# Ten modulation pieces outside the ring, vectors fetched in two parts, and up projections with paired high and low halves

**Trace summary.** One profiled execution on the slowest core, in us unless ns is written; L12 is line 12 of the kernel. 1 busy time (PEld: TensorE's weight loads), 2 busy tenths in 40 slices (PEclk: granted clock), 3 DMA queues, 4 the chain that ended last, 5 costly groups with the idle time before them and its releaser, 6 DMA issues.

```text
span 837.0 us, 16006 instructions
## 1 busy us (share of the span) xinstructions
PE 821.6 (98%) x6776; PEld 807.2 (96%) x6776; DVE 602.6 (72%) x860; ACT 422.0 (50%) x558; POOL 37.8 (5%) x32
## 2 busy tenths in 40 slices
PE   6999999999999999999999999999999999999998
PEld 6889899999999999999999999999999999999998
DVE  5898989698898875666865587553787776577663
ACT  6747566627556344444764446564335534434330
POOL 3000000000000000000000000000000121111210
PEclk9999999999999999999999999999999999999999
DMA  8999758874536875554452534344535555455501
GB/s 310 386 369 348 281 181 291 313 269 174 211 128 245 317 258 188 175 202 152 156 197 101 201 106 166 134 152 157 196 110 199 202 202 195 169 190 195 180 21 51
DMA packets 25088, 169.01 MB, mean 202 GB/s; under 512 B 2880, under 2 KB 3136, under 8 KB 5184
## 3 DMA queue, kind: packets, MB, share of 16 engines
q1 hardware_dynamic: 24592, 167.78, 55.9%
q10 hardware_dynamic: 432, 0.30, 0.2%
HBM read 167.03 MB, written 1.05 MB: 201 GB/s over the span
## 4 chain that ended last, share of the span: by engine, by line
PE 84%; DVE 8%; DMA 4%; issue 1%; ACT 1%; SPq 0%; DVEq 0%; ACTq 0%
PE ps L1520 76%; PE ps L1582 3%; DVE raw L886 2%; DVE wlo L910 2%; DMA raw<-in_w_in 2%; DMA raw<-in_w_mem_kv 1%; DMA raw<-in_w_ada 1%; PE ps L1745 1%; ACT whi L426 1%; PE ps L1609 1%; PE ps L1774 1%; PE ps L1726 1%; PE ps L1725 1%; DVE probs L1082 0%; DVE x L1441 0%
## 5 line engine op out<-in xcount | busy, mean ns | idle before, releaser
L910 DVE TENSOR_TENSOR wlo<-raw,whi 128x2048 fp32r<-128x2048 f32 (+1 forms) x130 | 292.0, 2251 | 125.2 <-ACT whi L426 121.0
L426 ACT ACTIVATE whi<-raw 128x2048 fp32r<-128x2048 f32 (+2 forms) x139 | 250.7, 1810 | 122.7 <-PE ps L1520 110.1
L1520 PE MATMUL ps<-hhi,whi 128*128 128x256 f32 x888 | 255.6, 288 | 3.2 <-DVE wlo L910 3.2
L1520 PE MATMUL ps<-hlo,whi 128*128 128x256 f32 x888 | 251.1, 283 | 0.0
L1520 PE MATMUL ps<-hhi,wlo 128*128 128x256 f32 x888 | 251.1, 283 | 0.0
L1520 PEld LDWEIGHTS ps<-hhi,whi 128*128 128x128 f32 x888 | 170.1, 192 | 8.3 <-issue 4.3
L1520 PEld LDWEIGHTS ps<-hlo,whi 128*128 128x128 f32 x888 | 170.3, 192 | 0.1
L1520 PEld LDWEIGHTS ps<-hhi,wlo 128*128 128x128 f32 x888 | 170.1, 192 | 0.0
L1520 PE MATMUL ps<-ghi,whi 128*128 128x256 f32 x416 | 118.0, 284 | 0.0
L1520 PE MATMUL ps<-glo,whi 128*128 128x256 f32 x416 | 117.7, 283 | 0.0
L1520 PE MATMUL ps<-ghi,wlo 128*128 128x256 f32 x416 | 117.7, 283 | 0.0
(11 more groups left out here) (241 smaller groups left out, 1245.4 us busy)
## 6 DMA issues: line engine op xcount, KB each, us to landing
raw<-in_w_up SPq DMA_DIRECT2D x44, 1024.0 KB, 4.9
raw<-in_w_in SPq DMA_DIRECT2D x43, 1024.0 KB, 5.0
raw<-in_w_ada SPq DMA_DIRECT2D x24, 1024.0 KB, 6.9
raw<-in_w_down SPq DMA_DIRECT2D x22, 1024.0 KB, 4.9
raw<-in_branches SPq DMA_DIRECT2D x10, 1024.0 KB, 5.0
raw<-in_w_out SPq DMA_DIRECT2D x4, 1024.0 KB, 4.9
raw<-in_w_o SPq DMA_DIRECT2D x4, 1024.0 KB, 4.9
raw<-in_w_mem_kv SPq DMA_DIRECT2D x3, 1024.0 KB, 6.8
```

The source lines that it names most:

```text
L426: return nc.scalar.activation(dst, src, func, **kw)
L910: V.tensor_tensor(wlo[:, w % SPLIT, c:UNIT], raw[:, r % RAW, c:UNIT], f32(whi[:, w % SPLIT, c:UNIT]), ALU.subtract).then_inc(raw_done, 1)
L1520: ins = mm(out_, l, r, start=start and i == 0, stop=stop and i == 2, **kw)
```

**Timings so far.**

- time, median of 3 runs: 840.75 us (839.99 to 842.63)
- the profiled execution's own time: 838.93 us
- its span: 837.0 us
- TensorE matmul busy: 821.6 us, 98%, 6776 matmuls
- VectorE busy: 602.6 us, 72%
- ScalarE busy: 422.0 us, 50%
- GpSimd busy: 37.8 us, 5%
- granted TensorE clock, mean: 0.998 of full speed
- HBM read: 167.03 MB, 201 GB/s over the span

**Task.**

```python
def first_block(x, c, w_ada, b_ada, ...):
    cs = jax.nn.silu(c)
    mod = cs @ w_ada[l] + b_ada[l]                  # 1024 x 6144
    shift1, scale1, gate1, shift2, scale2, gate2 = jnp.split(mod, 6, axis=-1)
    h = _rmsnorm(x, norm1_g[l]) * (1.0 + scale1) + shift1
    proj = h @ w_in[l]
    # sliding window attention with sinks, and differential attention with lambdas
    x = x + gate1 * (merged @ w_out[l])
    h2 = _rmsnorm(x, norm2_g[l]) * (1.0 + scale2) + shift2
    x = x + gate2 * _conv_ffn(h2, w_up[l], conv_w[l], conv_b[l], w_down[l])   # gelu(conv(a)) * g
    return _rmsnorm(x, final_g)

def second_block(x, mem, ...):
    mem_n = rmsnorm(mem, g_mem)
    # short convolution, block attention, and attention over mem_n @ w_mem_kv, merged by gates
    x = x + merged @ w_o
    h2 = rmsnorm(x, g_ffn)
    a, b = jnp.split(h2 @ w_up, 2, axis=-1)
    a = causal_dwconv3(a, ffn_conv_w, ffn_conv_b)
    return x + (jax.nn.silu(a) * b) @ w_down
```

**Modification.** Three things change.

1. The first ten modulation pieces no longer take ring slots: they land in five side slots, laid over buffers that are used later (`x`, part of `yhi`, part of `proj`, `xt`, `xn`). The last two wait until x is normalised and turned. The waits that spaced out the first loads are gone.
2. The vectors come in two transfers: 16 columns (memory gain and c) first, the others later. Lambdas and sinks are replicated over the partitions by the host; the sinks are part of the vectors, and the lambdas are fetched after unit 1. VectorE's small preparations and the lambda products move behind.
3. From step 4 of the first feed-forward layer and step 3 of the second, the up projections are paired: high and low activations lie side by side, one matmul of 512 columns multiplies both by the high weights into the two halves of a bank, and the product with the low weights is added to the second half. ScalarE copies the second half out, VectorE adds the two. Value and gate then have one pair of banks each, without alternation. The second layer's loops over steps are unrolled.

The waits on a ring slot, here and in the rounding and splitting of weights, use `ring_slot` and `ring_landings` of the new ring order.

```diff
-VECTORS = [("b_ada", 48), ("norm1_g", 8), ("norm2_g", 8), ("final_g", 8), ("g_mix_2", 8), ("g_mem_2", 8),
-           ("g_ffn_2", 8), ("c", 8), ("diff_subln_g", 1), ("memq_gain_2", 1), ("memk_gain_2", 1),
+VECTORS = [("g_mem_2", 8), ("c", 8), ("b_ada", 48), ("norm1_g", 8), ("norm2_g", 8), ("final_g", 8), ("g_mix_2", 8),
+           ("g_ffn_2", 8), ("swa_sinks", 8), ("diff_subln_g", 1), ("memq_gain_2", 1), ("memk_gain_2", 1),
            ("moba_q_gain_2", 1), ("moba_k_gain_2", 1), ("b_gate_2", 24), ("conv_w_2", 12), ("conv_b_2", 4),
            ("conv_w", 66), ("conv_b", 22), ("ffn_conv_w_2", 66), ("ffn_conv_b_2", 22)]
+FIRST_VECTORS = 16
 COLUMN, NV = {}, 0
 for _name, _n in VECTORS:
...
+SIDE_SLOTS, SIDE_PIECES = 5, 10
+RING = [e for e in PLAN if e[0] == "w" or e[1] >= SIDE_PIECES]
+RING_OF = {e: q for q, e in enumerate(RING)}
...
+FIRST_PAIRED = (4, 3)
+PAIRED_A, PAIRED_G = ((0, 1), (2, 3)), ((2, 3), (0, 1))
...
+def ring_slot(entry):
+
+    return RING_OF[entry] % RAW
+
+
+def ring_landings(entry):
+
+    q = RING_OF[entry]
+    return q // RAW + (1 if q % RAW else 0)
...
+        side_x, _ = place("side_x", [P, 2, D], F32, at=x_at)
+        side_y, _ = place("side_y", [P, 2, 12 * S], F32, at=y_at)
+        side_proj, _ = place("side_proj", [P, 2, D], F32, at=proj_at + 8 * S * 4)
...
+        hhi, hlo = h_two[:, 0], h_two[:, 1]
+        ghi, glo = g_two[:, 0], g_two[:, 1]
+
+        def paired(f, j):
+            return j >= FIRST_PAIRED[f]
+
+        def half_of(banks, low):
+            return ps[:, banks[0]:banks[0] + 2, S * low:S * low + S]
...
+        side_slots = [side_x[:, :, :], side_y[:, :, 8 * S:12 * S], side_proj[:, :, :], xt[:, :, :], xn[:, :, :]]
...
-                if r >= RAW:
-                    sp.wait_ge(raw_done, it * BODY + (r - RAW + 1))
-                dst = raw[:, r % RAW:r % RAW + 1, :] if len(src.shape) == 3 else raw[:, r % RAW, :]
-                sp.dma_start(dst, src).then_inc(landed[r % RAW], 16)
+                q = RING_OF[PLAN[r]]
+                if q >= RAW:
+                    sp.wait_ge(raw_done, it * BODY + (RAW_OF[RING[q - RAW]] + 1))
+                dst = raw[:, q % RAW:q % RAW + 1, :] if len(src.shape) == 3 else raw[:, q % RAW, :]
+                sp.dma_start(dst, src).then_inc(landed[q % RAW], 16)
+
+            def load_beside(a):
+
+                i = a % SIDE_SLOTS
+                if a >= SIDE_SLOTS:
+                    sp.wait_ge(raw_done, RAW_OF["ada", a - SIDE_SLOTS] + 1)
+                elif i == 3:
+                    sp.wait_ge(sem("xn_ready"), NT)
+                elif i == 4:
+                    sp.wait_ge(sem("x_turned"), 1)
...
-                if r == 1:
-                    sp.wait_ge(sem("first_landed1"), 32)
                 if r == 2:
-                    sp.wait_ge(sem("first_landed2"), 32)
+                    sp.dma_start(vec[:, FIRST_VECTORS:NV], t["vectors"][:, FIRST_VECTORS:NV]).then_inc(sem("vec_landed"), 16)
+                    sp.dma_start(lam_in[:, :, :].rearrange("p a b -> p (a b)"), t["diff_lambda"])\
+                        .then_inc(sem("lam_landed"), 16)
                 if r == 3:
-                    sp.wait_ge(sem("first_landed3"), 32)
                     sp.dma_start(xt[:, :, :], t["x_rows"].rearrange("(a p) b -> p a b", p=P)).then_inc(sem("xt_landed"), 16)
-                    sp.wait_ge(landed[1], 16)
-                if r == 4:
-                    sp.wait_ge(landed[2], 16)
-                if r == 5:
-                    sp.wait_ge(sem("xt_landed"), 16)
 ...
+                if kind == "ada" and n < SIDE_PIECES:
+                    load_beside(n)
...
-            act.dma_start(vec[:, :], t["vectors"]).then_inc(sem("vec_landed"), 16)
+            act.dma_start(vec[:, 0:FIRST_VECTORS], t["vectors"][:, 0:FIRST_VECTORS]).then_inc(sem("first_vec_landed"), 16)
             act.wait_ge(sem("const_made"), MADE_EPS)
             copy(small[:, 164:165], eps, ACT.Sigmoid)
-            act.dma_start(lam_in[:, :, :].rearrange("p a b -> p (a b)"),
-                          t["diff_lambda"].rearrange("o a b -> o (a b)").to_broadcast([P, 4 * HD]))\
-                .then_inc(sem("lam_landed"), 16)
-            act.dma_start(sinks, t["swa_sinks"].to_broadcast([P, 8])).then_inc(sem("sinks_landed"), 16)
...
+                    if paired(f, j):
+                        act.wait_ge(gemm_done, it * BODY + (w0 + c + 1))
+                        act.wait_ge(sem(f"a_ready{f}"), it * STEPS + j)
+                        copy(a_low[:, :, :], half_of(PAIRED_A[f], 1)).then_inc(sem(f"a_low{f}"), 1)
+                        return
...
+                def gate_low(j, it=0):
+                    if paired(f, j):
+                        act.wait_ge(gemm_done, it * BODY + (w0 + 3 * j + 1))
+                        act.wait_ge(sem(f"glu_done{f}"), it * STEPS + j)
+                        copy(g_low[:, :, :], half_of(PAIRED_G[f], 1)).then_inc(sem(f"g_low{f}"), 1)
...
+                if a < SIDE_PIECES:
+                    dve.wait_ge(side_landed[a % SIDE_SLOTS], 16 * (a // SIDE_SLOTS + 1))
+                else:
+                    slot = ring_slot(("ada", a))
+                    dve.wait_ge(landed[slot], 16 * ring_landings(("ada", a)))
...
-            dve.wait_ge(sem("vec_landed"), 16)
-            V.tensor_scalar(gdiff, col("diff_subln_g"), 1.0 - LAM_INIT, None, ALU.mult)
-
-            V.tensor_scalar(gmoba, col("moba_q_gain_2"), col("moba_k_gain_2"), HD ** -0.5, ALU.mult, ALU.mult)
-            V.tensor_scalar(gmem, col("memq_gain_2"), col("memk_gain_2"), P ** -0.5, ALU.mult, ALU.mult)
-            V.tensor_scalar(half_bg, col("b_gate_2", n=24), 0.5, None, ALU.mult)
-            V.tensor_tensor(fgm, col("final_g", n=8), col("g_mix_2", n=8), ALU.mult).then_inc(sem("fgm_made"), 1)
+            dve.wait_ge(sem("first_vec_landed"), 16)
...
+            dve.wait_ge(sem("vec_landed"), 16)
+            V.tensor_scalar(gdiff, col("diff_subln_g"), 1.0 - LAM_INIT, None, ALU.mult)
+
+            V.tensor_scalar(gmoba, col("moba_q_gain_2"), col("moba_k_gain_2"), HD ** -0.5, ALU.mult, ALU.mult)
+            V.tensor_scalar(gmem, col("memq_gain_2"), col("memk_gain_2"), P ** -0.5, ALU.mult, ALU.mult)
+            V.tensor_scalar(half_bg, col("b_gate_2", n=24), 0.5, None, ALU.mult)
+            V.tensor_tensor(fgm, col("final_g", n=8), col("g_mix_2", n=8), ALU.mult).then_inc(sem("fgm_made"), 1)
+            split_low(MEMKV + 1, fold=False)
+            split_low(MEMKV + 2, fold=False)
...
+                        first = FIRST_PAIRED[f]
+                        inner = fa[:, b, :, 2:S + 2]
+                        dve.wait_ge(sem(f"a_low{f}"), it * STEPS + (j + 1 - first))
+                        ins = V.tensor_tensor(inner, half_of(PAIRED_A[f], 0), a_low[:, :, :], ALU.add)
+                        if f:
+                            ins.then_inc(sem("a_summed"), 1)
+                            dve.wait_ge(sem("a_summed"), it * STEPS + (j + 1 - first))
+                            ins = V.tensor_tensor(inner, inner, spread_r[:, :].unsqueeze(1).to_broadcast([P, 2, S]), ALU.mult)
+                        ins.then_inc(sem(f"a_ready{f}"), 1)
+                    elif f:
...
+                    elif paired(f, j):
+                        n = it * STEPS + (j + 1 - FIRST_PAIRED[f])
+                        dve.wait_ge(sem(f"g_low{f}"), n)
+                        V.tensor_tensor(pair(fp[:, b, :]), half_of(PAIRED_G[f], 0), g_low[:, :, :], ALU.add)\
+                            .then_inc(sem(f"g_summed{f}"), 1)
+                        dve.wait_ge(sem(f"g_summed{f}"), n)
+                        V.tensor_tensor(fp[:, b, :], fp[:, b, :], fg[:, b, :], ALU.mult).then_inc(sem(f"glu_done{f}"), 1)
...
+            def paired_channels(w, banks, two):
+
+                for i in range(2):
+                    for kt in range(KT):
+                        mm(ps[:, banks[i], :], wt(whi, w, kt, P * i, P, 256), two[:, :, kt, :], start=kt == 0, stop=False,
+                           skip_group_check=True)
+                        ins = mm(ps[:, banks[i], S:2 * S], wt(wlo, w, kt, P * i, P, 256), two[:, 0, kt, :], start=False,
+                                 stop=kt == KT - 1, skip_group_check=True)
+                ins.then_inc(gemm_done, 1)
...
+                    if paired(f, j):
+                        pe.wait_ge(sem(f"a_ready{f}" if kind == "a" else f"glu_done{f}"), it * STEPS + j)
+                        paired_channels(w, PAIRED_A[f] if kind == "a" else PAIRED_G[f], (h_two, g_two)[f])
+                        return
...
-                if f == 0:
-                    for c, (kind, j) in enumerate(FFN_MIDDLE):
-                        slot(len(FFN_HEAD) + c, kind, j)
-                else:
-                    with act.Fori(0, FFN_LOOPS) as it:
-                        for c, (kind, j) in enumerate(FFN_BODY):
-                            slot(len(FFN_HEAD) + c, kind, j, it)
+                for c, (kind, j) in enumerate(FFN_MIDDLE):
```

(37 more changed lines are left out.)

32 lines of the change are left out of this document (12 added, 20 removed).

**Effect.** Run time stayed within half a per cent, down by 0.43%.

| | before | after |
|---|---|---|
| time, median (9 runs each) | 839.99 us (838.24 to 842.63) | 836.92 us (834.63 to 837.24) |
| ratio, 95% interval | | 0.9957 (0.9943 to 0.9971) |
| profiled execution, its span | 838.93, 837.0 us | 837.24, 835.4 us |
| matmuls in the profile | 6776 | 6296 |
| PE busy | 821.6 us, 98% | 820.5 us, 98% |

A ratio of 0.9957 is 3.6 us of 839.99; its interval is 2.4 to 4.8 us, and the two medians differ by 3.1 us. The forecast was 8.3 us. The 480 matmuls are gone, and PE is about as busy as it was. In all rows PE is TensorE's matmuls, PEld its loads of weights, DVE VectorE, ACT ScalarE and POOL GpSimd.

The account below looks back on a forecast made before the run. The prediction took TensorE, 98% busy, to bound the kernel: 840.75 us less 5.6 for the left-out matmuls and 2.7 for the opening gives 832.4 us, range 825.5 to 838.

Parts of the forecast that it names:

- copies and sums that were put at nothing: Paired up projections: per three-unit step (17 us), two VectorE passes of 0.69 us and two ScalarE copies, all off TensorE.
- TensorE bounds the layers, so what it saves counts in full: Up projections: TensorE busy all 20.00 us of 20, so work taken from it there shortens the kernel directly.
- About 11.6 ns goes on each instruction beside its columns: Up projections: a 256-column matmul starts every 118.3 ns, its columns alone take 106.7 ns.
- 480 matmuls at 11.6 ns each, 5.6 us: Paired up projections, 14 units in the first block and 16 in the second: 16 matmuls fewer per unit save 5.6 us.
- The upside: Paired up projections: if the second load of the high weights sets the pitch, up to twice 5.6 us is saved.
- Each buffer has one whole unit to be emptied in, so I expect no new wait: Paired up projections: 48 matmuls, 5.7 us of TensorE work, to empty each buffer; VectorE busy 12.5 of 20 us.
- 2 to 4 us in the opening; I take 2.7: Opening: ten pieces outside the ring and earlier small vectors win back 2 to 4 us of TensorE's idle time, 2.7 taken.
- 10.2 us of idle time: Opening, TensorE idle: 5.5 us in the first 10, 1.6 from 10 to 20, 2.5 from 40 to 50, 0.6 from 50 to 60.
- The two late side slots holding up the load queue: Opening: slots waiting for x hold weights back some 10 us, opening loses 9 us, whole about 844 us; slower by over 0.3%: 0.08.

**Why the kernel gained 3.6 us and not the 8.3 us forecast.**

The change of width between matmuls took back half of what each left-out matmul was to save: 6.6 ns came of each in place of the 11.6 ns forecast, 3.2 us in place of 5.6. The rest of the miss is an opening that gained 1.1 to 1.5 us in place of 2.7, and 1.2 us for copies and sums that were put at nothing. At equal clock (the traced span times the granted clock, in the mean over runs) the way from the kernel before to the kernel after has three measured parts: the new opening with nothing paired takes 1.1 us less; the copies, sums and banks of the pairs, still with three matmuls each, take 1.2 us more; leaving out the 480 matmuls in 30 units takes 3.3 us less. That makes 3.1 us, beside 3.6 us (2.4 to 4.8) by the ratio of the times.

- **TensorE bounds the layers, so what it saves counts in full: right.** With the pair issued as three matmuls again and all else kept, each unit took 5.76 us in place of 5.655, and the kernel 839.22 us in place of 836.92.
- **"About 11.6 ns goes on each instruction beside its columns": the right mechanism, mis-read.** It came from 169 matmuls in 20 us. Such a count includes matmuls that were already running at the window's edge; the starts in the timeline are 120.0 ns apart, and the columns alone are 106.7, so the cost is 13.3 ns. Appended streams of one width confirm a nearly fixed cost: 120.0 ns for 256 columns, 173.4 for 384, 227 to 228 for 512, which is 13.3 to 14.5 ns over the columns.
- **"480 matmuls at 11.6 ns each, 5.6 us": the step that failed.** It measured 3.2 us, 6.6 ns for each matmul left out. The saved instruction is worth 13.3 ns only if the two that remain cost what they cost in streams of their own, 226.9 + 120.0 = 346.9 ns. In turn, 512 and 256 columns take 353.4 ns, against 360.0 for three of 256; the change of width takes half of the gain back. It does so in two banks without accumulation too (354 ns), and hardly when two of each follow each other (348 ns). Why a change of width costs time stays open.
- **The upside, that the load of the high weights sets the pace and twice as much is won: wrong**, and the same numbers say so.
- **"Each buffer has one whole unit to be emptied in, so I expect no new wait": right inside the layers, wrong at their end.** From step to step no wait of TensorE came. Behind the last step of the first layer, VectorE splits weights for the second block and only then updates x. ScalarE's copy of the low half and VectorE's sum put the product's rounding 2.70 us behind the activation instead of 1.39 us, and all behind it late. TensorE waited 1.08 us for the first activations of the second block, before 0.19 us, and 0.2 and 0.4 us at two places where it had not waited. With the last gate alone unpaired the first wait was 0.19 us again, the other two were gone, and the kernel took 835.93 us, the least of all.
- **"2 to 4 us in the opening; I take 2.7": too much.** With nothing paired the new opening brought 839.10 us against 839.52, or 1.1 us at equal clock, and six traces of it are ahead by 0.6 to 2.3 us, 1.5 in the mean. In the two traces of before and after, TensorE's waits up to 70 us add up to 11.0 and 9.2 us. The forecast named 10.2 us of idle time and took a share of it, without asking of each wait what ends it. Half of that idle time lies in the first 10 us, put down in part to the gated first loads; without the gates the DMA share there is 0.74, as it was with them (0.75). From 10 to 40 us the DMA engines were full before (1.01, 1.01 and 0.97 busy) and are so after (1.02 at 421 to 424 GB/s). TensorE's longest wait behind its first, 2.5 us before and 2.1 us after, ends with the split of a unit whose load lands at 38.9 us before and 38.1 after; with the queue full and the loads in this order it came 0.8 us earlier and no more. Whether another order of the loads would bring it sooner was not tried. What the change did win is bytes: 419 to 424 GB/s from 30 to 60 us in place of 356 to 374, and with them the next wait, 0.6 us at 51.9 us, is gone. On the other side the wait that ends at 30.6 us grew from 0.75 to 1.26 us. Behind 43 us TensorE works without a gap. VectorE looked like the limit in the chain of waits, since its sums and TensorE ended together; with half of the sums left out, the scores started at 70.25 us against 69.45, and at 68.5 if a stretch of lower clock is taken off, 0.9 us earlier in one trace and not the 3 us that a limit by VectorE would have given.
- **The two late side slots holding up the load queue:** the queue did wait for x to be turned, until 25.1 us, but had enough transfers under way; the DMA share from 20 to 40 us was 1.02. This risk did not come about.

The trace agrees with the Trainium skill, DMA: Bandwidth & Descriptors, Where 436 GB/s comes from, which puts the limit of a core's DMA ports at 435 GB/s: the full stretches of the kernel after, from 10 to 60 us, moved 419 to 424.

The Trainium skill, TensorE: Matmul & The Clock Gate, Back-to-back issue gap, gives N / 2.4 + 2.5 ns for an isolated matmul and about 131 ns for 512 columns in a stream with weight loads. The trace disagrees with both for these fp32r matmuls with a load each: 120.0 ns for 256 and 227 ns for 512 columns, a cost of 13.3 ns in place of 2.5. The measurement decides. The Trainium skill, TensorE: Matmul & The Clock Gate, LDWEIGHTS (loading the stationary operand), gives P / 1.2, 107 ns for 128 columns of weights; the stream of 128 columns took 110 ns a matmul, more than twice its 53.3 ns of columns, which agrees with a floor by the loads.

**What to carry to other kernels.**

Take the cost of an instruction from the starts in the timeline, not from a count in a window, and price a merged form by the stream that it makes: two widths in turn can cost more than the two in streams of their own. Where a change adds steps between a matmul and its use, look at the ends of the stages as well as at the steady state, since there the chain is short and something else stands behind it in the queue. And idle time of the bounding engine is open to a change only if what ends it can move: with full DMA engines, earlier issues move little.

**What the hardware showed that was not expected.**

- Matmuls of 512 and 256 columns in turn take 353 to 354 ns a pair, 6.5 ns more than the 346.9 ns of the two in streams of their own, with and without accumulation; 512 and 128 in turn settle at 340 ns, 3 ns more than 226.9 + 110. The cause is open.
- Where the granted clock is 0.50, the level of 1.2 GHz (from 438 to 440 us before), the 256-column matmuls start 213 ns apart, which is 256 columns at 1.2 GHz and nothing on top; the 13.3 ns show only at 2.4 GHz. In the opening before they start 213 ns apart from 7.8 to 10 us as well, and 120 ns apart from 11.7 us on, though the row of the granted clock says 1.00 for both: there the starts and that row are at odds.
- During the 32 small matmuls of 2 columns at about 435 us, or just behind them, the granted clock fell to the lower level in all eight traces, for 3.3 us in the three without matmuls of 512 columns and 6.9 us in the five with them. Over all runs the mean granted clock of before and after is the same (0.9956 and 0.9959), so that the paired units lengthen it is not shown. Behind TensorE's wait of about 2 us that ends at 42 to 43 us it fell in three of the seven traces with the new opening, for 3.4 us; behind the wait of 2.5 us there before it did not. One stretch of 3.4 us costs 1.7 us, about half of what this change gained.
